# Joining two stages in the middle of an eight-core backbone layer, and changing which queue issues the projection's stores

## What was changed

The second and third blocks become one. The convolution's bands hold 64 rows of weights without the zeros and are triple-buffered; each channel takes two matmuls on quadrants of the array in place of one on all of it. The modulation's 32 weight loads and its matmuls go between the fills, GpSimd's folds run beside them, and both scans follow each other on VectorE, which also makes half of the first eight W copies. The y product follows the convolution in the same block. The correction `mlo` is stored once and loaded with the taps. Near the end of the block the next block's first loads are issued. In the projection the read-back of `u` is issued in the step after its store, GpSimd instead of SyncE issues the nine tap stores of a step, and the first three `it_d` loads move to that block's end.

```diff
-                if tau <= NT and tau % 2 == 0:
-                    s_ = tau // 2
-                    sp.wait_ge(u_out, 16 * s_ + 16)
-                    for t in range(8):
-                        sp.dma_start(out=u8[...], in_=u_dd[s_]...).then_inc(u8_in, 16)
+                if tau % 2 == 1 and tau - 1 <= NT:
+                    load_u8(tau // 2)
...
-                if 1 <= tau <= NP:
-                    sp.wait_ge(k0_ok, p + 1)
-                    sp.dma_start(out=k_d[p, :, 31 * 16:32 * 16], in_=Kz).then_inc(k_out, 16)
-                    for j in range(4):
...
+                    pool.wait_ge(k0_ok, p + 1)
+                    pool.dma_start(out=k_d[p, :, 31 * 16:32 * 16], in_=Kz).then_inc(k_out, 16)
+                    for j in range(4):
...
+            sp.wait_ge(it_out, 32 * NP)
+            for p in range(3):
+                sp.dma_start(out=it[p]..., in_=it_d[p]...).then_inc(itl_in[p], 16)
```

SyncE's queue in the joined block:

```diff
+            sp.wait_ge(w_mm, NP)
+            load_wm(0)
+            load_wm(1)
+            for i in range(32):
+                if i + 2 < 32:
+                    load_wm(i + 2)
+                if i % 2 == 1:
+                    b = i // 2
+                    sp.wait_ge(c_mm, 4 * b + 4)
+                    if b + 3 < 16:
+                        load_band(b + 3)
+                    if b % 2 == 1 and b // 2 + 2 < 8:
+                        load_hg(b // 2 + 2)
+                    sp.wait_ge(c_ev, 4 * b + 4)
+                    sp.dma_start(out=cv_d[b], in_=cvs[b % 2]).then_inc(cv_out[b % 2], 16)
+            sp.wait_ge(mlo_out, 16)
+            for i in range(2):
+                sp.wait_ge(cv_out[i], 128)
+            for p in range(NP):
+                load_y(p)
+                if p == 10:
+                    sp.wait_ge(h_ok, 8)
+                    sp.dma_start(out=cv, in_=cv_d...)
+                    sp.dma_start(out=cb_bc, ...)
+                    for q in range(4):
+                        sp.dma_start(out=hs0[:, q, :], in_=x_d[...])
```

TensorE, ScalarE and VectorE:

```diff
                 for i in range(8):
                     ch = 8 * c8 + i
-                    mm = pe.matmul(B(f % 8)[...], lhsT=band[(f // 4) % 2][:, :, :, ch % 32]..., rhs=hg[b % 2][:, :, ch], ...)
+                    for h in range(2):
+                        mm = pe.matmul(B(f % 7)[64 - 64 * h:128 - 64 * h, ...], lhsT=band[bb % 3][64 * h:64 * h + 64, :, ch % 32],
+                                       rhs=hg[b % 2][64 * h:64 * h + 64, :, ch], tile_position=(64 * h, 64 - 64 * h), ...)
                 mm.then_inc(c_mm, 1)
+                if f % 2 == 1:
+                    i = f // 2
+                    if i % 4 == 0 and i >= 4:
+                        pe.wait_ge(mod2_cp, i // 4)
+                    pe.wait_ge(wm2_in[i % 2], 16 * (i // 2 + 1))
+                    for k in range(2):
+                        kk = 2 * (i % 4) + k
+                        mm = pe.matmul(B(7)[0:1, :], lhsT=cs2[:, kk:kk + 1], rhs=wm2[i % 2][:, k, :], ...)
+                    mm.then_inc(mod2_mm, 1)
...
+            for p in range(8):
+                dve.wait_ge(w_mm, p + 1)
+                wcopy(cp, p, 1).then_inc(w_ed, 1)
+            c = Chain(dve, scan_step)
+            dve.wait_ge(w_ed, 8)
+            dve.wait_ge(w_ea, 8)
+            scan(dve, c, 0)
+            dve.wait_ge(w_ea, 24)
             scan(dve, c, 1)
```

More of the change, by code:

```diff
@@ L182, in build @@
     win = A.alloc([8, 1536], BF16)
+    xs_off = (A.mark() + 31) // 32 * 32
     xs = [A.alloc([4, 1024], F32) for _ in range(2)]
+    it = [A.at(xs_off + 4096 * i, [2, 2, 4, 128], BF16) for i in range(3)]
+    itl_in = sems("itl_in", 3)
     xn = A.alloc([4, 1024], BF16)
@@ L276, in _, with load_u8 @@
             sp.dma_start(out=r2_d.rearrange("b j c -> j b c"), in_=cwb[0:127]).then_inc(r2_out, 16)
+            def load_u8(s_):
+                sp.wait_ge(u_out, 16 * s_ + 16)
+                for t in range(8):
+                    sp.dma_start(out=u8[16 * t:16 * t + 16, :, s_, :], in_=u_dd[s_].rearrange("(g c) (t x) -> t c g x", c=16, t=8)[t]).then_inc(u8_in, 16)
             for tau in range(TAUS):
@@ L796, in build @@
     A.release(u8_mark)
-    given_back = list(taken)
-    W = [A.alloc([N, 32], F32) for _ in range(2)]
+    given_back = [s for s in taken if s not in itl_in]
+    bc_off = A.mark()
+    band = [A.alloc([64, 32], BF16) for _ in range(3)]
+    cvs = [A.alloc([RP, 32], BF16) for _ in range(2)]
+    A.off = max(A.off, bc_off + 20480)
+    mrow2 = A.alloc([2, 512], F32, 1)
+    A.off = max(A.off, bc_off + 24576, xs_off)
+    it_mark = A.mark()
+    A.alloc([3, 2048], BF16)
+    A.release(it_mark)
@@ L802, in build @@
+    wm2 = [A.alloc([2, 512], F32) for _ in range(2)]
+    wt2 = A.alloc([1024], F32)
+    ws2 = A.alloc([1024], BF16)
+    g1bc = A.alloc([1024], F32)
+    brow2 = A.alloc([512], F32, 1)
+    m2c = A.alloc([16], F32)
+    m2r = A.alloc([128], F32, 16)
     Hs = A.alloc([NB + 1, 32], F32)
     sct = A.alloc([2, NB, 32], F32)
-    m_mark = A.mark()
-    it = [A.alloc([2, 2, 4, 128], BF16) for _ in range(3)]
+    cs2 = A.alloc([8], F32)
+    hg_off = A.mark()
     hg = [A.alloc([RP, 64], BF16) for _ in range(2)]
-    band = [A.alloc([2, 64, 32], BF16) for _ in range(2)]
@@ L809, in build @@
[L809 to L812, removed]
+    A.off = max(A.off, hg_off + 16384, persist_mark + 141600)
+    w_off = (A.mark() + 31) // 32 * 32
+    A.alloc([67584 // 4], F32)
+    W = [A.at(w_off + 33792 * i, [N, 32], F32) for i in range(2)]
@@ new lines, in build @@
+    lt = [A.at(bc_off + 4096 * i, [2, 64, 16], BF16) for i in range(3)]
+    ot = [A.at(bc_off + 12288 + 4096 * i, [2, 2, 32, 16], BF16) for i in range(2)]
+    yst = [A.at(hg_off + 4096 * i, [2, NX, 4], BF16) for i in range(2)]
+    H = [A.at(hg_off + 8192 + 2048 * i, [2, 2, NX], BF16) for i in range(2)]
+    w1_off = w_off + 33792
+    mlo = A.at(w1_off, [32, 8, 16], BF16)
+    lorep = A.at(w1_off + 8192, [32, 16], BF16)
+    mlo_d = dt_mid("mlo_d", [NP, 128, 2, 128])
+    hgl_in, bd_in = sems("hgl_in", 2), sems("bd_in", 3)
@@ L813, in build @@
+    f_off = w_off
+    h_in = [sems(f"h_in{i}_", 4) for i in range(2)]
+    cv_in, wg_in, cb_in = sem("cv_in"), sem("wg_in"), sem("cb_in")
     swp = lambda a: a.rearrange("p s (r q) -> p s r q", r=2)[:, :, ::-1, :]
@@ L867, in load_hg, with load_wm @@
             def load_hg(b):
[L868 to L869 removed]
                 sp.dma_start(out=hg[b % 2], in_=hg_d[b]).then_inc(hgl_in[b % 2], 16)
[L872 removed]
+            def load_wm(i):
+                if i >= 2:
+                    sp.wait_ge(mod2_mm, i - 1)
+                n, k0_ = MODN[i // 4], 2 * (i % 4)
+                sp.dma_start(out=wm2[i % 2], in_=wmod_d[:, n, k0_ * 512:(k0_ + 2) * 512].rearrange("p (k c) -> p k c", k=2)).then_inc(wm2_in[i % 2], 16)
@@ new lines, in load_y @@
+            def load_y(p):
+                if p >= 3:
+                    sp.wait_ge(y_mm, p - 2)
+                for t in range(8):
+                    sp.dma_start(out=lt[p % 3][16 * t:16 * t + 16, :, 0:56].rearrange("p g j c -> p g (j c)"),
+                                 in_=k_d[p].rearrange("(g c) x -> c g x", g=2)[:, :, (7 - t) * 16:(63 - t) * 16]).then_inc(lt_in[p % 3], 16)
+                sp.dma_start(out=lt[p % 3][:, :, 56:64].rearrange("p g j c -> p g (j c)"), in_=mlo_d[p]).then_inc(lt_in[p % 3], 16)
+                if p >= 2:
+                    sp.wait_ge(y_mm, p - 1)
+                sp.dma_start(out=ot[p % 2].rearrange("p d r t c -> p (d r t c)"), in_=ot_d[p].rearrange("p d x -> p (d x)")).then_inc(otl_in[p % 2], 16)
@@ L873, in _ @@
+            for t in range(8):
+                sp.dma_start(out=lorep[16 * t:16 * t + 16].rearrange("p (q g) c -> p q g c", g=2), in_=lo_d.rearrange("(g c) q x -> c q g x", g=2)).then_inc(lo_in, 16)
+            for p in range(3, 6):
                 load_it(p)
@@ L875, in _ @@
                 load_hg(b)
+            for p in range(6, 9):
+                load_it(p)
+            for b in range(3):
                 load_band(b)
-            for p in range(3, NP):
+            for p in range(9, NP):
                 load_it(p)
[L879 to L884, removed]
+            sp.wait_ge(w_mm, NP)
+            load_wm(0)
@@ L886, in _ @@
+            sp.wait_ge(cv_in, 16)
+            sp.wait_ge(cb_in, 16)
+            for q in range(4):
+                sp.wait_ge(h_in[0][q], 16)
         @block.gpsimd
         def _(pool):
-            for i in range(2):
[L889 to L894, removed]
@@ new lines, in fold @@
+            def fold(i):
+                k = FOLDK[i]
+                if i == 0:
+                    pool.wait_ge(g1_in, 16)
+                if i == 4:
+                    pool.wait_ge(fo_ok, 4)
+                    pool.tensor_scalar(out=g1bc, in0=g1bc, scalar1=0.5, scalar2=None, op0=ALU.mult).then_inc(m2_step, 1)
+                    pool.wait_ge(m2_step, 1)
+                if i >= 1:
+                    pool.wait_ge(fo_out, 16 * i)
+                pool.dma_start(out=wt2, in_=wout_d[:, k, :]).then_inc(wt2_in, 16)
```

(79 more changed lines are left out.)

237 lines of the change are left out of this document (71 added, 166 removed).

## The program it belongs to

```python
zx = modulate(rmsnorm(h, norm1_g), sh1, sc1) @ w_in          # projection, 1024 -> 512 + 1024
ux = zx[..., :D_S5].reshape(nb, seq, 32, 16)                 # 32 groups of 16
stx_f = s5_scan(ux, disc_f, h0_f, False)                     # complex diagonal scans, both directions,
stx_b = s5_scan(ux, disc_b, h0_b, True)                      # started from the context's final states
mix = concat([s5_mixer(ux, stx_f, stx_b, ...),               # C h + D u, GELU, GLU
              conformer_conv(zx[..., D_S5:], conf_w, ...)])  # GLU, depthwise conv of width 31 in rows of 64, LN, SiLU
h = h + g1 * (mix @ w_out)
h = h + g2 * conv_ffn(h, norm2_g, sh2, sc2, w_up, cw, cb, w_down)   # d_ff 2816, depthwise conv of width 3
return rmsnorm(h, final_g)
# sh1, sc1, g1, sh2, sc2, g2 = split(silu(c) @ w_mod + b_mod, 6)
```

## Baseline

| what | from the profile |
|---|---|
| PE / DVE / ACT / POOL busy, share of the span | 83% / 50% / 34% / 14% |
| projection's last matmul (L427) starts | 681.02 |
| W matmuls (L910) | 693.97 to 742.92 |
| first scan's first operation (L824) | 726.01 |
| convolution fills (L927) | 745.15 to 871.96 |
| first matmul of the third block (L1091, modulation) | 897.08, after 25.12 idle for `wmod` |
| y product (L1108), starts of two pairs late in the block | 1112.30 and 1118.59 |
| last y matmul (L1129); GpSimd's last fold store (L1039) | 1153.99; 1191.01 |
| `wmod` loads | 32, 512.0 KB each, 4.5 us to landing |

### Its profile

One profiled execution on the slowest core, in us unless ns is written; L12 is line 12 of the kernel. 1 busy time (PEld: TensorE's weight loads), 2 busy tenths in 40 slices (PEclk: granted clock), 3 DMA queues, 4 the chain that ended last, 5 costly groups with the idle time before them and its releaser, 6 DMA issues.

```text
span 3515.9 us, 47207 instructions; the slowest of 8 cores (3476.5 to 3515.9 us)
## 1 busy us (share of the span) xinstructions
PE 2924.5 (83%) x15369; PEld 1413.8 (40%) x15633; DVE 1772.7 (50%) x2981; ACT 1208.1 (34%) x1912; POOL 492.9 (14%) x673
## 2 busy tenths in 40 slices
PE   5377687764567169999999999999999999999997
PEld 2133343454123034444444444444444444444443
DVE  4356465455840065545546446455464465554643
ACT  2254464442225232333224223333242232332421
POOL 1001010100112354111101101101011011011100
PEclk8798898975888689999999999999999999999998
DMA  8677757655555555525425335244253353442531
GB/s 240 122 153 176 162 149 156 138 167 176 154 158 166 140 181 157 150 89 146 130 68 172 116 91 153 89 143 134 71 171 111 91 156 97 132 138 72 162 103 60
DMA packets 281254, 478.19 MB, mean 136 GB/s; under 512 B 134244, under 2 KB 176436, under 8 KB 277811
## 3 DMA queue, kind: packets, MB, share of 16 engines
q1 hardware_dynamic: 251541, 360.81, 37.4%
q0 software_dynamic: 29472, 114.35, 11.6%
HBM read 399.43 MB, written 102.38 MB: 143 GB/s over the span
## 4 chain that ended last, share of the span: by engine, by line
PE 56%; DVE 4%; issue 2%; ACT 2%; SPq 1%; POOL 1%; DMA 0%; DVEq 0%; ACTq 0%; POOLq 0%
PE ps L1478 17%; PE ps L1451 16%; PE ps L1454 14%; PE ps L1412 6%; PE ps L1387 1%; DVE arena L1638 1%; SPq L1242 1%; DVE arena L1582 1%; DVE arena L1591 1%; DVE arena L1629 1%; ACT arena L1498 1%; ACT arena L1542 1%; PE ps L1398 1%; PE ps L1427 1%; DVE arena L1622 1%
## 5 line engine op out<-in xcount | busy, mean ns | idle before, releaser
L1542 ACT ACTIVATE arena<-ps,arena 128x512 f32<-128x512 f32 x352 | 242.0, 687 | 1431.6 <-PE ps L1451 1405.7
L1451 PE MATMUL ps<-arena 128*128 128x512 bf16 x2796 | 678.1, 385 | 3.9 <-ACT arena L1514 2.0
L1454 PE MATMUL ps<-arena 128*128 128x512 bf16 x2754 | 658.1, 379 | 3.3
L1478 PE MATMUL ps<-arena 128*128 128x512 bf16 x2752 | 605.9, 380 | 11.2 <-issue 5.2
L1629 DVE SCALAR_TENSOR_TENSOR arena<-ps,arena 128x504 f32<-128x504 f32 x352 | 261.0, 742 | 493.5 <-ACT arena L1542 493.2
L1451 PEld LDWEIGHTS ps<-arena 128*128 128x128 bf16 x2816 | 277.7, 99 | 337.1 <-issue 19.3
L1454 PEld LDWEIGHTS ps<-arena 128*128 128x128 bf16 x2816 | 276.1, 98 | 334.6 <-issue 4.5
L1478 PEld LDWEIGHTS ps<-arena 128*128 128x128 bf16 x2816 | 274.6, 98 | 337.7 <-issue 9.9
L1679 DVE TENSOR_TENSOR arena<-ps,arena 128x512 f32<-128x512 f32 x128 | 88.6, 692 | 513.2 <-PE ps L1478 513.2
L1631 DVE SCALAR_TENSOR_TENSOR arena<-ps,arena 128x504 f32<-128x504 f32 x352 | 261.4, 743 | 37.3 <-DVE arena L1629 0.9
L1525 ACT ACTIVATE arena<-arena 128x512 f32<-128x512 f32 x352 | 250.6, 712 | 28.4 <-DVE arena L1631 28.4
(11 more groups left out here) (159 smaller groups left out, 2996.5 us busy)
## 6 DMA issues: line engine op xcount, KB each, us to landing
arena<-wu_d SPq DMA_DIRECT2D x352, 512.0 KB, 3.7
arena<-x SPq DMA_DIRECT2D x16, 2048.0 KB, 9.8
y<-arena POOLq DMA_DIRECT2D x64, 512.0 KB, 4.0
arena<-x POOLq DMA_DIRECT2D x56, 512.0 KB, 10.2
arena<-wmod SPq DMA_DIRECT2D x32, 512.0 KB, 4.5
wu_d<-wup POOLq DMA_DIRECT2D x4, 2816.0 KB, 26.9
arena<-wdn POOLq DMA_DIRECT2D x22, 512.0 KB, 5.1
u_dd<-arena SPq DMA_DIRECT2D x9, 1024.0 KB, 11.8
```

What stands on the lines that cost most here:

```text
L1451: mm = pe.matmul(B(bg), lhsT=w[:, k, 128:256], rhs=hn2[:, k, :], start=k == 0, stop=k == 7)
L1454: mm = pe.matmul(B(bv), lhsT=w[:, k, 0:128], rhs=hn2[:, k, :], start=k == 0, stop=k == 7)
L1478: mm = pe.matmul(B(6 + o % 2), lhsT=actb[:, f, s_ * 128:(s_ + 1) * 128], rhs=wd_bf[:, f, hf * 512:(hf + 1) * 512], start=f == 0, stop=f == ...
L1542: act.activation(out=cvb[n % 3], in_=B(pair(n)[0]), func=AF.Copy, scale=fwv[:, f, 1:2]).then_inc(tap0, 1)
```

## On the chip

New time over old: 0.9583, so faster.

The kernel after took 3368.0 and 3368.14 us, against 3507.8 to 3526.99 for the kernel before: a ratio of 0.9583, with an interval of 0.9552 to 0.9615. The profiled execution took 3368.0 us.

What follows compares the result with a forecast made beforehand. Between projection and feed-forward no engine was full; waits and block barriers lay on the path, and the joined block's longer chain, TensorE's, would decide. 3527 - 163 - 12 - 25 = 3327, predicted as 3330 us, range 3265 to 3405.

Steps and rivals of the forecast that it cites:

- 163 us from the middle of the kernel: Joined block: ends at about 1035 us, where the last block began at about 1198 before, a gain of 163 us.
- 25 from the projection: Projection: waits behind SyncE's store of u shrink, GpSimd's nine tap stores a step take some back; 25 us gained.
- 12 from the last block's start: Last block's start: early loads of cv, bias and x save about 12 us; the mix loads are still needed.
- 40 MB at 240 GB/s: Fills with the modulation: bands, hg, stored results and wmod at 240 GB/s take 21 to 22 us per eight fills, 175 in all.
- its own sum (1031 to 1035): Joined block's end on TensorE: W, fills, y buffers, pairs and tail, given as about 1035 us.
- 16 pairs at 6.3 us: Y product on TensorE: 16 pairs at 6.3 us each, after 10 us to fill the y buffers and before 10 of tail.
- the forecast's two chains: Joined block: VectorE's copies, scans and y pairs end near 1027 us; TensorE's W, fills and y product at about 1035.
- 41 us were counted (694 to 735): W stretch on TensorE, ahead of the fills: W ends near 735 us, 41 us counted.
- 248 us in a row: VectorE in the joined block: two scans of 119 and 129 us follow W copies until about 713, ending near 965.
- The forecast's way to a slower kernel: Interleaved loads at only 125 GB/s and GpSimd's store issues delaying the norm's scales 5 us a step: about 3600 us; chance 0.02.
- The 36.7 us that the forecast counted on: Projection: TensorE loses 36.7 us to a wait traced to stores held up behind SyncE's store of u.
- the 46 it named beside them: Projection: TensorE loses 46 us to another such wait, beside its one long wait of 52.1 us.

## Looking back

### Why the prediction was right on the side and too large in size

The forecast was 3330 us, a ratio of 0.944, as the sum of three terms: 163 us from the middle of the kernel, 25 from the projection, 12 from the last block's start. Measured was a ratio of 0.9583. From the slowest cores of the two profiled executions: the middle, from its first matmul to the last block's first load of mix, gave 108.9 us, the time to its first matmul 25.5, the start of the last block 18.8, and the rest cost 3.7; together 149.5. The forecast took its gain from 3527 us, where the profiled execution before took 3517, and that hid 10 of the 50 us by which the gain was too large.

**The main cause.** The joined block lets transfers run beside work that before stood in another block. With the modulation and the gate folds alone put back between the y pairs, and all else as after, the kernel took 3427.7 us in place of 3368: their place in the convolution is worth 59 of the 150 us. Between the fills they cost 80 us (96.5 to 176.5), and they take 104 us off the y product (239.3 to 135.5) and 29 off the fold tail behind it. Of the other 90 us the traces of before and of that kernel show 30 in the fills (126.8 to 96.5, the queues' share up from 0.51 to 0.91), 20 up to the first W matmul, 20 in the y product, 15 in the waits before and behind it, 10 at the start of the last block and 4 in the rest, less 10 that the W stretch lost. The 30 us in the fills are not fewer bytes: both traces have 21.1 MB there; the queues, which stood idle between two bands before, hardly do. The smaller edits inside the joined block (the third band buffer, the removed barrier, the shared W copies, the early loads) were not taken out one by one, so how they share these 90 us is open.

**The convolution's stretch: size right.** The sum was 40 MB at 240 GB/s, 175 us; the trace has 42.5 MB at 241 GB/s in 176.5 us. That it is the bytes was not clear from this: ScalarE waited 45.5 us for stores there. With a third result buffer these waits vanished and the stretch stayed at 175.5 us, at 236 GB/s. From 770 to 792 us, one period of eight fills with its wait for wmod, the queues are busy to 0.98. With the modulation's loads at an eighth of their bytes the stretch fell to 156.5 us: 132.2 that TensorE is busy and 24.3 in six waits for wmod, one with each of the six loads of hg there. The first of these loads, 64 KB, was used 8.4 us after its issue, behind a load of 1024 KB, where such loads take 4.5 us in the median. So a second limit lies 20 us below the first, the order in which the loads land. That is read from the trace; no run changed the order.

**The y product: the step that failed.** The middle gave 54 us less than the 163 that were forecast: 35 are in the y product, 19 in the W stretch, 3 in the tail, 1 in the fills, less 4 by which the forecast had rounded up its own sum (1031 to 1035). "16 pairs at 6.3 us", 101 us, took the spacing of two pairs late in the old block for all. The stretch took 135.5 us: four waits in the stretch (3.83, 8.40, 2.30, 10.78 us, together 25.3), and about 9 us from matmuls behind each wait at half rate (6.33 and 6.59 us for a group that takes 4.50). The 3.83 us are for ScalarE's copy of the transposed modulation rows, and the other three waits have three causes. The first mix stores stood behind GpSimd's last folds: with two folds moved behind later pairs, the 8.40 us are gone. The early loads of the next block stood in front of the taps: with them issued five pairs later, the 10.78 us were 4.27. The second scan ended only when the ninth pair needed it: with these two folds moved, the kernel did not get faster, and that pair waited 9.81 us in place of 2.30. Hence the forecast's two chains, counted as alternatives with the longer one deciding, in fact meet in the middle of the y product.

**The W stretch: mis-sized.** 41 us were counted (694 to 735), 60.2 measured, 9 more than before: W waits 6.31 and 7.94 us for it_d loads that stand in the queue behind hg and bands, where it waited 7.24 once before.

**The scans: lengthened by the folds beside them.** The forecast took their length from the old blocks, 248 us in a row; they took 262. The second one's end, 961.43 us, is what the ninth pair needs. On all eight cores the two scans together took 261.1 to 262.1 us in the kernel after, with eight folds of GpSimd beside them; 257.3 to 257.8 with two folds moved behind y pairs; and 240.4 to 240.8 with the folds and the modulation put back into the y product. So the new place of this work costs VectorE 21 us. The forecast had no term for folds beside the scans. VectorE's first and last full-width scan operation in the kernel with both put back:

```profile
705.04 43.73 DVE L878 TENSOR_TENSOR arena<-arena 128x704 f32<-128x704 f32 x44 [0.17 <-DVE arena L1206]
...
944.72 0.89 DVE L899 TENSOR_TENSOR arena<-arena 128x704 f32<-128x704 f32 x1
```

**The projection: won inside, half lost at its end.** The forecast was 25 us, from store waits that would go. With the read-back and the tap stores moved and the rest as before, the kernel gained about 9 us (0.9946 to 1.0002 of before). The last matmul starts 22 us earlier in the median over the cores, but behind it the block's end takes 22 to 24 us in place of 12, for transfers that nothing covers any more: the last read-back, the last tap stores and the store of lo_d land together. Loading the first it_d tiles ahead of the block's end shortens that to 18.4 us. In the whole change the first W matmul comes 25.5 us earlier on the slowest cores, but 20 us in the median over the cores, and 14 to 17 us in four other kernels that differ from it only behind the projection. So the term was too large, and its agreement on the slowest core is luck.

The forecast's way to a slower kernel, loads at 125 GB/s beside stores that hold up the norm, did not come: the joined stretch ran at 241 GB/s. The 125 GB/s was one stretch of 50 us; over its whole y product the kernel before moved 157. Nor do its own terms reach the 3600 us that it names: 40 MB at 125 in place of 240 GB/s are some 145 us and 5 us in each of 16 steps are 80, which gives about 3550. Waits for stores did not all leave the projection, though. Before, TensorE waited there 36.7 and 23.2 us for VectorE's gate and ScalarE's copies, and 46.2 for the normalised tile beside the one long wait; afterwards the last is 93.4 and the others 0.7 together. The 36.7 us that the forecast counted on did go, and the 46 it named beside them doubled. Waits on PE and ACT after the change, in the projection:

```profile
PE ps L413 <- DVE arena L654: 145.6, 15, 52.2
...
ACT arena L562 <- DMA ot_d<-arena: 68.9, 3, 23.3
```

Three waits of ScalarE, of 23 us each, for an ot_d store of 256 KB go along with it. Each follows one of the three 2816 KB casts of wup that GpSimd issues in the loop (at 234.94, 368.65 and 501.74 us); before the change waits for the stores of hg_d and k_d, up to 17.5 us, stood behind the casts. No run moved the casts, so this is read from the traces only.

The Trainium skill, Perfetto Trace Analysis, "Optimization Strategy", says that regimes with different contended engines may gain by being interleaved. This case agrees: moving the modulation and the folds out of the y product, where TensorE is busy for 176 of 239 us, into the fills, where it is busy for 59 of 96.5, gained 59 us.

### What to carry to other kernels

Where one stage leaves TensorE idle for its loads, small matmuls of another stage can stand between its own, together with their loads. Count the joined stretch by its bytes: here 42.5 MB at 241 GB/s. The convolution's queues were busy to 0.91 without the modulation, so its loads made the stretch 80 us longer; the gain is that the y product and its tail became 133 us shorter. Then look for the next chain just below the one that you count: a spacing read from the calm end of a block is a lower bound for the whole of it. A long wait in a trace need not be a limit: ScalarE's 45.5 us for stores could be taken away without a change in the stretch, and what TensorE itself waited for, wmod, added up with its busy time to the stretch in each of the three kernels (136.2 + 40.3, 132.2 + 24.3, 141.8 + 33.6 us). When a transfer is moved one step back in a loop, look at the last step, where nothing hides it. And when work moves to an idle engine beside a chain on another, measure the chain again: here the scans grew by 21 us.

### What the runs showed of the hardware

- A channel's 128x128 matmul with half its weights zero, and two 64x64 matmuls on opposite quadrants, cost nearly the same: 64 in 8.42 us (131 ns a channel) before, at a granted clock of 0.50; 256 in 14.33 us (112 ns a channel) with the modulation put back into the y product, at 0.56, and 64 in 3.77 us (118 ns a channel) later in that stretch, at 0.50; 32 in 2.00 us (125 ns a channel) beside the modulation, at 1.00. TensorE's weight loads are busy for nearly all of this time, 8.12 of 8.30 us before and 14.16 of 14.30 with the pairs.
- Behind idle gaps TensorE's next work often ran at half rate: four f32 modulation matmuls took 3.57 us behind a gap of 4.62 us, at a granted clock of 0.50 (1.2 GHz), and 1.88 us from 766.20 on, at 1.00 (2.4 GHz).
- A scan operation of VectorE that takes 0.89 us took 2.86 when it began at 942.29 us, while GpSimd's fold ran from 941.40 to 944.40. The Trainium skill, SBUF — State Buffer, "SBUF: two separate sides", says that a VectorE operation with two SBUF inputs and a GpSimd operation that reads SBUF lock one another out for a whole instruction; the two rows agree with it, since the operation ends 0.89 us after 944.26, close to the fold's end. It was no single case: beside the fold from 805.46 to 807.79 the operation that began at 805.55 took 3.00 us, and beside the one of 914.00 the one that began at 914.46 took 2.85. Two scans of 240.4 to 240.8 us with no fold beside them took 261.1 to 262.1 with eight.

```profile
914.00 2.56 POOL L1009 TENSOR_TENSOR arena<-arena 128x1024 bf16<-128x1024 f32 x1 [5.05 <-DMA arena<-wout]
...
914.46 2.85 DVE L899 TENSOR_TENSOR arena<-arena 128x704 f32<-128x704 f32 x1
```

- A 2816 KB cast from DRAM to DRAM, issued by GpSimd, landed in 33.7 us in the median, and stores of SyncE's queue that were issued beside it took nearly as long. The DMA view of the kernel after, core 6, from 505 to 540 us, behind the third cast (tile, queue, operation, size, us to landing):

```profile
u_dd<-arena SPq DMA_DIRECT2D x1, 1024.0 KB, 32.7
it_d<-arena SPq DMA_DIRECT2D x1, 256.0 KB, 31.0
ot_d<-arena SPq DMA_DIRECT2D x1, 256.0 KB, 2.5
```

  A 256 KB store of it_d, issued at 509.08, took 31.0 us, and one of ot_d of the same size, issued at 538.55, when the cast of 501.74 was some 37 us old, took 2.5. In the kernel before a 512 KB store of hg_d beside such a cast took 27.0 us, and the cast 26.8.
